# A trunk with an expert mixer: u rows and v rows gathered apart, dots begun in the top-k stage, row slots lent by x

**Profile.** The page is one execution under the profiler, slowest core; times in us unless marked ns, Lnnn a source line. Parts: engine busy times, 40 slices in busy tenths (PEclk is TensorE's granted clock), DMA queues, the critical chain, the costliest instruction groups (busy, mean ns, idle before and its releaser), DMA issues. The chain is left out here.

```text
span 4839.5 us, 59988 instructions
## 1 busy us (share of the span) xinstructions
PE 4250.1 (88%) x21636; PEld 3779.1 (78%) x21636; DVE 3243.5 (67%) x5829; ACT 1741.1 (36%) x3557; POOL 1404.4 (29%) x708
## 2 busy tenths in 40 slices
PE   6979999888889989869899779799998897998996
PEld 6769999888778888847777665699988886888885
DVE  4769777677678778736666530237757776788786
ACT  2131333566533333322222210223346664333333
POOL 1123455333323223201122210134543332232231
PEclk8989999999889999989999889899999998999998
DMA  5435344788899999800110111124457889999994
GB/s 203 166 136 196 136 150 148 264 303 306 303 364 357 358 366 356 330 29 36 42 42 26 40 52 52 38 101 145 144 180 297 303 306 334 370 359 352 368 356 182
DMA packets 346193, 1039.55 MB, mean 215 GB/s; under 512 B 17216, under 2 KB 197696, under 8 KB 292288
## 3 DMA queue, kind: packets, MB, share of 16 engines
q1 hardware_dynamic: 289344, 631.09, 36.5%
q0 software_dynamic: 56704, 406.87, 21.9%
HBM read 915.08 MB, written 122.16 MB: 214 GB/s over the span
## 5 line engine op out<-in xcount | busy, mean ns | idle before, releaser
L442 PE MATMUL ov_p<-acts_p,wide_v_p 128*128 128x448 f32 x6144 | 1311.2, 377 | 177.5 <-DVE acts_p L1411 177.5
L442 PEld LDWEIGHTS ov_p<-acts_p,wide_v_p 128*128 128x128 f32 x6144 | 1196.3, 195 | 292.1 <-DVE acts_p L1411 135.8
L442 PE MATMUL he_p<-h_p,wide_early_p 128*128 128x448 f32 x3456 | 697.3, 363 | 7.6 <-POOL wide_early_p L900 7.6
L442 PEld LDWEIGHTS he_p<-h_p,wide_early_p 128*128 128x128 f32 x3456 | 647.0, 188 | 52.4 <-ACT gelu_early_p L961 9.8
L442 PE MATMUL hl_p<-h_p,wide_late_p 128*128 128x448 f32 x2688 | 591.1, 377 | 15.1 <-DVE wide_late_p L1251 15.1
L442 PEld LDWEIGHTS hl_p<-h_p,wide_late_p 128*128 128x128 f32 x2688 | 513.9, 195 | 54.5 <-issue 15.5
L1099 POOL DMA_INDIRECT rows_late_p<-in_table,ids_p x128 | 318.6, 2489 | 602.0 <-DVE acc_p L1127 542.4
L900 POOL TENSOR_TENSOR wide_early_p<-ring,wide_early_p 128x1024 fp32r<-128x1024 f32 x144 | 369.3, 2565 | 399.3 <-ACT wide_early_p L956 399.3
L1378 ACT ACTIVATE acts_p<-hidden_in_p 128x448 fp32r<-128x448 f32 x256 | 148.2, 579 | 645.1 <-DVE hidden_in_p L1407 644.8
L1212 ACT ACTIVATE hot_p<-hot_p,idT_p 128x128 f32<-128x128 f32 x896 | 274.6, 389 | 289.0 <-DVE hot_p L1258 288.8
L1407 DVE TENSOR_TENSOR hidden_in_p<-hidden_in_p,gbuf_p 128x448 f32<-128x448 f32 x256 | 157.8, 616 | 309.1 <-DMA hidden_in_p<-hidden 309.1
(11 more groups left out here) (291 smaller groups left out, 6278.2 us busy)
## 6 DMA issues: line engine op xcount, KB each, us to landing
ring<-in_stream SPq DMA_DIRECT2D x162, 2048.0 KB, 10.0
gates<-staged_p SPq DMA_DIRECT2D x28, 2048.0 KB, 7.0
gbuf_p<-gates SPq DMA_DIRECT2D x64, 896.0 KB, 12.5
hidden_in_p<-hidden SPq DMA_DIRECT2D x64, 896.0 KB, 20.1
hidden<-gelu_early_p SPq DMA_DIRECT2D x144, 224.0 KB, 2.1
hidden<-gelu_late_p SPq DMA_DIRECT2D x112, 224.0 KB, 4.1
ada_ineven_in<-in_ada_rows SPq DMA_DIRECT2D x16, 1024.0 KB, 5.1
ada_inq<-in_ada_rows SPq DMA_DIRECT2D x16, 1024.0 KB, 5.0
```

The source lines that it names most:

```text
L442: last = nc.tensor.matmul(out, lhsT=w, rhs=rhs[:, c, part, cols_], start=start and n == 0, stop=stop and n == 2)
```

**Timings so far.**

| | us |
|---|---|
| median of 3 runs | 4844.43 |
| lowest and highest | 4838.56, 4847.39 |
| the profiled execution | 4841.1 |
| its span, first to last instruction | 4839.5 |
| TensorE busy in it | 4250.1 |
| VectorE busy | 3243.5 |
| ScalarE busy | 1741.1 |
| GpSimd busy | 1404.4 |

**Task.**

```
q = (h @ w_q).reshape(nt, PEER_HEADS, 2, PEER_DKEY // 2)
s = jnp.einsum("thzd,hzkd->thzk", q, sub_keys)
v1, i1 = lax.top_k(s[:, :, 0], PEER_TOPK)
v2, i2 = lax.top_k(s[:, :, 1], PEER_TOPK)
cand = (v1[..., :, None] + v2[..., None, :]).reshape(nt, PEER_HEADS, 256)
top_v, top_i = lax.top_k(cand, PEER_TOPK)
ids = jnp.take_along_axis(cand_ids, top_i, axis=-1)
gates = jax.nn.softmax(top_v, axis=-1)
u, v = u_tab[ids], v_tab[ids]
act = gelu(einsum("tkd,td->tk", u, x))
out = einsum("tk,tkd->td", gates * act, v)
```

**Change tried.** Instead of one table with u and v side by side there are two, and a row of either is gathered by a transfer of its own, 128 rows of 1,024 floats. What was a unit becomes two jobs, a dot and an add, each with its own slot of half the size. The jobs of a layer stand in one list, cut by stage: top-k has 48 dots, scatter 76 dots and 48 adds, values 68 dots and 144 adds, dots and adds in turn as far as both last. In top-k 12 dots stand among the instructions of each of tiles 1 to 4, and GpSimd fetches a row behind 12 of the weight subtracts of each tile.

Slots: xT's memory is lent out as five slots from the top-k stage to the end of scatter. For this x is written to DRAM during the norm and read back at the start of values. Scatter has these five and six of its own, values twelve of its own. The weight of a dot is no longer computed unit by unit: ScalarE takes the gelu of 48 dots at the start of scatter, of 76 at the start of values and of 68 inside values, and VectorE multiplies by the gates. The loops of GpSimd and VectorE in top-k are written out.

```diff
+DOTS_BY_STAGE = (48, 76, 68)
+ADDS_BY_STAGE = (0, 48, 144)
+LENT_SLOTS = TOK * NCH // D_MODEL
+LATE_SLOTS, V_SLOTS = 6, 12
...
+def unit_jobs():
+    dots, adds, stages = 0, 0, []
+    for n, (n_dots, n_adds) in enumerate(zip(DOTS_BY_STAGE, ADDS_BY_STAGE)):
+        d = [("dot", u) for u in range(dots, dots + n_dots)]
+        a = [("add", u) for u in range(adds, adds + n_adds)]
+        both = min(len(d), len(a))
+        stages.append([job for pair in zip(d[:both], a[:both]) for job in pair] + d[both:] + a[both:])
...
# norm_modulate, SyncE
+                            sp.dma_start(x_park, xT[:, :, :]).then_inc(x_parked, 16)
                             sp.wait_ge(halves_turned, calls_)
...
# top_keys, GpSimd
+                    for e in range(EARLY):
+                        pool.wait_ge(his_done, e + 1)
+                        nc.gpsimd.tensor_tensor(wide[:, e % 2, 1, :], ring[:, e % SLOTS, :], wide[:, e % 2, 0, :].bitcast(F32),
+                                                ALU.subtract).then_inc(blocks_used, 1)
+                        for n in range(1, TILES):
+                            j = e - BEGIN[n] - 1
+                            if 0 <= j < DOTS_PER_TILE:
+                                if n == 1 and j == 0:
+                                    pool.wait_ge(ids_ready, 1)
+                                rows_in.fetch(pool, units, (n - 1) * DOTS_PER_TILE + j, jobs_done)
...
# top_keys, VectorE: 12 calls of dots(), eight of them before the exponents' input
                         best8(lambda j: v.max(best[:, j, 0:8], sc[:, j, :]), H2)
+                        dots()
                         best8(lambda j: v.max_index(besti[:, j, 0:8], best[:, j, 0:8], sc[:, j, :]), H2)
+                        dots()
...
+            def fetch(self, pool, units, k, jobs_done):
+                (kind, u), n = self.jobs[k], len(self.slots)
+                if k >= n:
+                    pool.wait_ge(jobs_done, self.first + k - n + 1)
                 pool.indirect_dma_start(
+                    out=self.slots[k % n], out_offset=None, in_=((u0, v0), (u1, v1))[self.layer][kind == "add"],
+                    in_offset=bass.IndirectOffsetOnAxis(ap=units.ids(u), axis=0)).then_inc(slot_landed[k % n], 16)
+
+            def work(self, dve, units, k, jobs_done):
+                (kind, u), s = self.jobs[k], k % len(self.slots)
+                row_in = self.slots[s]
+                dve.wait_ge(slot_landed[s], self.target[k])
+                if kind == "dot":
+                    nc.vector.tensor_tensor_reduce(out=row_in, in0=row_in, in1=units.tokens(u), scale=1.0, scalar=0.0,
+                                                   op0=ALU.mult, op1=ALU.add,
+                                                   accum_out=units.raw[:, u:u + 1]).then_inc(jobs_done, 1)
+                    return
...
+        def gelu_units(act, units, a, b, n, jobs_done, gelued):
+            act.wait_ge(jobs_done, JOB_NUMBER["dot", b - 1] + 1)
+            nc.scalar.activation(units.raw[:, a:b], units.raw[:, a:b], ACT.Gelu).then_inc(gelued, 1)
...
# scatter_gates, VectorE
+                            for k in jobs_at[m]:
+                                rows_in.work(dve, units, k, jobs_done)
...
# values, SyncE
+                        sp.dma_start(xT[:, :, :], x_park).then_inc(x_back, 16)
                         load_factors(0)
```

More of the change, by code:

```diff
@@ L1119, in add_unit @@
[L1119 to L1127 removed]
+                    for n in range(TILES):
+                        tile_steps(n, n - 1 if n else None, n if n < SPARSE_TILES else None)
@@ new lines, in hybrid_trunk, with __init__ @@
+        class StageRows:
+            def __init__(self, layer, stage, slots):
+                self.layer, self.jobs, self.slots = layer, STAGE_JOBS[stage], slots
+                self.first = sum(len(STAGE_JOBS[n]) for n in range(stage))
+                self.target = []
+                for k in range(len(self.jobs)):
+                    landed_count[k % len(slots)] += 1
+                    self.target.append(16 * landed_count[k % len(slots)])
+            def fetch(self, pool, units, k, jobs_done):
+                (kind, u), n = self.jobs[k], len(self.slots)
+                if k >= n:
+                    pool.wait_ge(jobs_done, self.first + k - n + 1)
+                pool.indirect_dma_start(
+                    out=self.slots[k % n], out_offset=None, in_=((u0, v0), (u1, v1))[self.layer][kind == "add"],
[9 more added lines that the diff above has]
+                    return
+                w, a = units.weight[:, u:u + 1], units.acc(u)
+                if u % ENTRIES == 0:
+                    nc.vector.tensor_scalar(a, row_in, w, None, ALU.mult).then_inc(jobs_done, 1)
+                else:
+                    dve.wait_ge(jobs_done, JOB_NUMBER["add", u - 1] + 1)
+                    nc.vector.scalar_tensor_tensor(a, in0=row_in, scalar=w, in1=a, op0=ALU.mult,
+                                                   op1=ALU.add).then_inc(jobs_done, 1)
@@ L1175, in _ @@
                     def _(pool):
-                        fetch_entries(pool, layer, units, rows_in, fetched, used, 0, FETCHED_HERE)
+                        for k in range(len(rows_in.jobs)):
+                            rows_in.fetch(pool, units, k, jobs_done)
                     @block.tensor
@@ L1261, in hots @@
                             last.then_inc(hots_ready, 1)
[L1263 to L1268 removed]
+                        weigh_units(dve, units, 0, EARLY_DOTS, 0, gelued, weighted)
+                        dve.wait_ge(weighted, 1)
                         lo(0)
@@ L1335, in _ @@
                     def _(pool):
-                        fetch_entries(pool, layer, units, rows_in, fetched, used, FETCHED_HERE, UNITS)
+                        for k in range(len(rows_in.jobs)):
+                            rows_in.fetch(pool, units, k, jobs_done)
                     @block.tensor
```

188 lines of the change are left out of this document (81 added, 107 removed).

**Estimate beforehand.** TensorE was taken to bound top-k, no full engine scatter, late DMA engines values. Top-k +43, scatter -60 and values -40 gave -57 per layer, -114 in two, from 4841.1 to 4727; as median 4730 us, range 4635 to 4830.

**Outcome.** Run time went down by 3.3%.

The changed kernel takes 4682.8 us (median of 4 runs, 4679.6 to 4693.1) against 4845.9 for the kernel before in the same comparison: a ratio of 0.9669, 95% interval 0.9653 to 0.9686, or 163 us less. The prediction was 4730 us, 4635 to 4830. The profiled execution after took 4693.1 us (span 4691.4).

What follows compares the result with a forecast made beforehand.

Steps and rivals of the forecast that it cites:

- Scatter: Scatter stage: more slots and ready add weights end the waits for rows; 460 to 400 us, minus 60 per layer.
- three resources near one limit won't mesh perfectly, so I take 400: Scatter: TensorE 380 us, DMA 384 and VectorE 341 would not overlap fully, so the stage was put at 400 us.
- scatter keeps its waits: Rival, scatter: DMA there at 0.95, VectorE still waits, scatter gives only 25 us; kernel 4800 us; chance 0.18.
- Top-k: Top-k stage: eight dots delay the exponents' input, stalling TensorE; 10.8 us in each of 4 tiles, plus 43 per layer.
- The walk: Top-k, VectorE's list in a tile: row waits plus eight dots of 1.6 us make the exponents' input ready at 48.9 us.
- The rival of free dots: Rival, top-k: exponents come 1.6 us late, tiles cost 3 us, +12 per layer; kernel 4668 us; chance 0.14.
- Values: Values stage: 212 half rows and the return of x give 672 us of DMA time; stage 704 us, minus 40.
- at the share held now, 0.954: Values: 672 us of DMA time at an unchanged DMA share of 0.954 makes the stage 704 us.
- the DMA engines are what is late: Values: VectorE's 155.7 us wait for hidden blocks, and TensorE's wait behind it, were read as late DMA engines.
- TensorE's floor: Values: 3,072 matmuls at 0.208 us, 639 us, plus 27.5 and 7 at the start and 8 of drain: 682 us.
- The return of x: Start of values: reading back 2.6 MB ahead of the first factors takes 7 us, counted once, as DMA time.
- A transfer costs by its count: Rival: a half row takes three quarters of a whole one's engine time; kernel about 5145 us; chance 0.04.

Runs made afterwards that it cites:

- the later exponential: Changed kernel with ScalarE's exponential after the tenth instead of eighth gelu in tiles 1 to 4 of top-k: 4620.5 us.
- the half dots: Changed kernel with each dot and add in values taking only 512 of a row's 1024 floats, rows fetched whole: 4615.2 us.
- the two cuts: Changed kernel, values only: 50 of 212 row fetches left out, 4609.7 us; or dots and adds over half a row, 4615.2 us.
- the later place: Changed kernel with x read back ahead of the loads of values' 17th of 32 groups, not before the first factors: 4661.9 us.
- The third buffer: Kernel before with a third buffer for a group's gates and hidden values in values, four whole row slots instead of six: 4722.4 us.

**Why the prediction was right, and where it was not.**

**The direction and its sum.** +43 - 60 - 40 per layer were forecast; +31 - 75 - 38 came in layer 0 and +39 - 76 - 37 in layer 1. Two terms were mis-sized: scatter by 15 and 16 us, top-k by 12 and 4. Together with values (2 and 3 us the other way) that is 42 of the 47 us between 4730 and 4683.

**Scatter** (-60 forecast, -75 and -76 measured). The two numbers in it were right: TensorE's pace, 56 x 6.65 = 372 (373.3 measured), and rows that no longer come late. The step that failed is "three resources near one limit won't mesh perfectly, so I take 400". They meshed at a DMA share of 0.94; TensorE's pace with its start was the whole stage. The reason given, a prefetch of eleven, was more than needed: six slots do the same. The rival that scatter keeps its waits fell: no row is waited for.

**Top-k** (+43 forecast, +31 and +39 measured). The mechanism was right, and the later exponential shows that it was most of it (27 of 31 us, 32 of 39). The walk came to 48.9 us for the exponents' input; it was ready at 612.88, 47.2 us behind the tile's first search at 565.72. The dots took 1.425 us, not 1.6. And the first of the two table loads, which I had put behind the wait, runs ahead of it (604.91): 1.28 us hidden in each tile. The waits were 6.7 to 7.9 us instead of 9.7. What was put at nothing, GpSimd's fetches and the transfers, came to 4 and 7 us per layer at most, in part through the stores of hidden values, a wait that the prediction does not name. The rival of free dots was wrong for this order of ScalarE's work and nearly right two blocks later.

**Values** (-40 forecast, -38 and -37 measured) came out for a reason that was only half there, and the close number is in part luck. Price (2.65 taken, 2.68 measured) and rows (294 us, 298) held. But the wait for hidden blocks, which was to get shorter, did not, and -38 is made of two parts that the sum does not have: the stream is 52 us shorter and starts 14 us later after scatter's last hl matmul (43.9 us, 29.7 before). The stream before:

```profile
L442 PE MATMUL ov_p<-acts_p,wide_v_p x3072: 358/366/742, 1346.7 to 2064.5; 128*128 128x448 f32 x192
```

The step that failed is "at the share held now, 0.954": I took that share as what the DMA engines can give. It was what the loop of loads let them give. I had read the two waits that show it as "the DMA engines are what is late", though a load that is late because it was asked for late looks the same. Two more numbers hang on this: VectorE at 538 us, "no bound" (543 measured), was in the loop, as the half dots show; and TensorE's floor of 682 was too high, since at clock 1.00 the 3,072 matmuls take 624 us and not 639. The change has both fewer bytes and less work on VectorE (590 to 543 us), and each of the two shortens the loop, as the two cuts show; which share of the 38 us each has was not tried.

**The return of x.** "Once, as DMA time", 7 us, was right for its bytes and wrong for its place: at the head of the stage it cost 20 us, of which the later place gave back 13 in layer 0 and 9 in layer 1.

**A transfer costs by its count.** 212 half rows took 298 us, 1.41 us each; 128 whole ones 338.5 us, 2.64 each. The ratio is 0.53. The Trainium skill, page "DMA: Bandwidth & Descriptors", section "Anatomy of one DMA", with its 2.0 us fixed for each transfer, would have given my estimate of 0.73. The measurement decides: with some twelve transfers asked for ahead, no fixed time per transfer shows in the engines' time.

**What to carry to other kernels.**

A wait for a transfer says that it landed late, not that the engines are full: look up when it was asked for and what released it, and if that is the consumer's own last step, try one more buffer before fewer bytes (here 82 us for two layers, with the same bytes). When work is put in front of a producer, find the consumer's place in its own fixed order; here moving the consumer two places cost one constant and gave back 62 us. Count a buffer's turn (time held from request to release) against the pace of the bound, and stop adding slots there.

**What the runs showed that I had not expected.**

A DMA share of 1.00 in the windows is not a full load: the same 500 us moved 354 GB/s at 1.00, 380 at 1.04, 383 at 1.05 and 391 at 1.04. The share counts the time in which packets are under way, and they are under way longer when they are asked for in bursts behind one wait; that last clause is argued, not shown. The Trainium skill, page "DMA: Bandwidth & Descriptors", section "Where 436 GB/s comes from", has some 358 GB/s, half of what an HBM stack gives two cores, as what binds transfers between HBM and SBUF. The change's 354 seemed to fit that, but the three other kernels, each on one core, went 6 to 9% above it.

The third buffer, with four whole slots instead of six, took 126 us off the kernel before, three quarters of what the whole change gave.
